# Second block's experts: the down products of step q-1 stand between the gate products and the up products of step q, and their eviction goes ahead of the gate's

## The chip, the cores and the metric

One NeuronCore of a Trainium2 chip runs the whole program in one launch. The metric is the device time of that launch in microseconds (us); lower is better. TensorE is called PE, VectorE DVE, ScalarE ACT, GpSimd POOL and SyncE SP, as the profile does. SP computes nothing here: it reads small tables into registers and issues the DMAs that bring weights.

## What is computed

The reference runs two transformer blocks on 512 tokens of width 1024. The change is in the last part of the second one, a two-level mixture of 16 experts. Each token is routed to two of them:

```python
g_star = jnp.argmax(softmax(hf @ wg + bg), axis=-1)          # one of 4 groups
top_v, top_i = lax.top_k(softmax(e_sel), TOP_K)              # 2 of its 4 experts
a = jnp.einsum("nd,edf->nef", hf, w_gate)                    # 1024 -> 256
b = jnp.einsum("nd,edf->nef", hf, w_up)                      # 1024 -> 256
u = jax.nn.silu(a) * b * combine[..., None]
y = jnp.einsum("nef,efd->nd", u, w_down)                     # 256 -> 1024
```

All numbers are fp32. One expert has three matrices of 1 MiB (1.05 MB): gate, up, down.

## The kernel before

The kernel does only the products that the routing asks for. The 1024 (token, expert) pairs are sorted into blocks of 32 rows that belong to one expert, 48 blocks at most, and these are laid out as 4 columns of 12 steps. A step (`q`, 0 to 11; `NQUAD` is 12) takes one block of each column, so 128 rows; each column sits in its own strip of 32 columns of the PE array with its own weights. A column keeps one gate, one up and one down matrix in SBUF (`ring_jk[i][:, 0]`, `ring_jk[i][:, 1]`, `down_s[:, i]`), in one copy each. When a column comes to another expert, all three are loaded anew. In a step where the expert stays, the DMA is issued all the same, with a condition (`cond=changed`) that makes it move nothing. A table of wanted steps spreads the changes over the loop:

```python
BEGIN_STEP = ((0, 3, 4, 7), (0, 2, 5, 8), (0, 3, 6, 9), (0, 1, 5, 9))
```

On PE a step is a row of pieces, named here by letters: **G(q)** are the gate products (`gate_up(q, 0)`), **U(q)** the up products (`gate_up(q, 1)`), both on line 3081; **H(q)** are the two transposes of the hidden activations (`turn_hidden`, line 3070); **N(q)** is a thin product that names the rows of a later block (`name_rows`, line 2265 in this part); **X(q)** transposes gathered token rows for step q (`turn_rows`, line 3062); **D(q)** are the down products (`down`, line 3095). In this trace a group of "x64" on line 3081 is one G or one U, and "x32" on line 3095 one D. Written out by hand, the order of step q before is G(q), H(q-1), U(q), N(q+2), X(q+1), D(q-1). At the end, `join` (line 3108) folds the last two steps' results into the tokens.

ACT evicts the gate sums through SiLU (`silu`, line 1251), copies the transposed hidden activations (`hidden_turned`, line 1257), copies the two halves of the down sums (`y_out`, line 1264) and sends them to memory with four DMAs (line 1270). `silu(q)` waits for both halves of `gate_up(q)`. DVE multiplies SiLU by the up sums (`hidden`, line 2167), scales gathered rows (line 2160), and marks rows for a later step (`find_rows`, to line 2131). POOL gathers token rows from memory.

SP's queue is one list in program order, and the change doesn't touch it:

```python
for q in range(1, NQUAD + 1):
    ago = here
    if q < NQUAD:
        here = [block_of_step(q, i) for i in range(NSLOT)]      # lines 701, 702
        for half in range(2):
            sp.wait_ge(sem("gate_up_halves"), 2 * (q - 1) + half + 1)
            for i in range(NSLOT):
                load_half(i, half, *here[i])                    # line 693
    if q > 1:
        sp.wait_ge(sem("down_halves"), 2 * (q - 1))
    for i in range(1 if q == 1 else 0, NSLOT):
        load_down(i, *ago[i])                                   # line 697
```

So SP issues, for each q: the gate loads of step q once G(q-1) is done, the up loads of step q once U(q-1) is done, and after both the down loads of step q-1, once D(q-2) is done. `gate_up_halves` counts finished halves in PE's order and `down_halves` the finished halves of D.

Of the kernel before, what the change touches and what calls it, by code (L numbers as in the profile page):

```python
# [44 lines left out]
NQUAD = -(-((2 * T + E2 * (BLK - 1)) // BLK) // 4)  # L45
# [136 lines left out]
def build(nc, A, out):  # L182
    with ExitStack() as ctx:
# [5 lines left out]
        def sem(name):  # L189
            name = next((shared for shared, stages in SHARED.items() if name in stages), name)  # L190
            if name not in sems:
                sems[name] = ctx.enter_context(nc.semaphore(name))
            return sems[name]

        def reached(name, value):

            return sem(name), value + next((stages[name] for stages in SHARED.values() if name in stages), 0)
# [596 lines left out]
        def _(act):  # L794
# [452 lines left out]
            def silu(q):  # L1247
                act.wait_ge(sem("gate_up_halves"), 2 * (q + 1))
                if q:
                    act.wait_ge(sem("q_hid"), q)  # L1250
                act.activation(sgb, PS[2 + q % 2][:, 0:FF], ACT.Silu).then_inc(sem("b_silu"), 1)

            def hidden_turned(q):
                act.wait_ge(sem("q_turn_h"), q + 1)
                if q:
                    act.wait_ge(sem("down_halves"), 2 * q)
                act.activation(hbT, PS[5][:, 0:FF].rearrange("p (i s) -> p i s", i=2), ACT.Copy).then_inc(sem("q_hidT"), 1)

            def y_out(q):
                if q >= 2:  # L1260
                    act.wait_ge(sem(f"y_out{q % 2}"), 16 * NSLOT * (q // 2))
                for half in range(2):
                    act.wait_ge(sem("down_halves"), 2 * q + half + 1)
                    act.activation(ybuf[q % 2][:, 512 * half:512 * (half + 1)], PS[6 + half][:, :], ACT.Copy).then_inc(sem("q_y"), 1)
                if q in LATE:
                    return
                act.wait_ge(sem("q_y"), 2 * (q + 1))
                by_step = y_rows.rearrange("(c q r) d -> q c r d", c=NSLOT, q=NQUAD)
                for c in range(NSLOT):
                    act.dma_start(by_step[q, c], ybuf[q % 2][BLK * c:BLK * (c + 1), :]).then_inc(sem(f"y_out{q % 2}"), 16)  # L1270

            for q in range(NQUAD):
                if q:
                    hidden_turned(q - 1)
                silu(q)
                if q:
                    y_out(q - 1)
            hidden_turned(NQUAD - 1)
            y_out(NQUAD - 1)
            act.activation(small[:, 43:44], small[:, 40:41], ACT.Sqrt)  # L1280
# [972 lines left out]
        def _(pe):  # L2253
# [784 lines left out]
            def name_rows(q):  # L3038
                pe.wait_ge(sem("row_hits"), q)
                if q > 1:  # L3040
                    pe.wait_ge(sem("row_ids"), q - 1)
                product(PS[4][:, q:q + 1], [(row_hits[:, t, :], token_id[:, t:t + 1]) for t in range(TT)]).then_inc(sem("ids_mm"), 1)
# [12 lines left out]
            def turn_rows(q):  # L3055
                pe.wait_ge(sem(f"rows_in{q % 4}"), 16 * (q // 4 + (1 if q % 4 else 0)))
                for i in range(2):
                    if q:
                        pe.wait_ge(sem("q_xb"), 2 * (q - 1) + i + 1)
                    for k in range(4):  # L3060
                        c = 128 * (4 * i + k)
                        ins = nc.tensor.transpose(PS[i][:, 128 * k:128 * (k + 1)], rows_in[q][:, c:c + 128], ident)  # L3062
                    ins.then_inc(sem("q_turn_x"), 1)

            def turn_hidden(q):
                pe.wait_ge(sem("q_hid"), q + 1)
                if q:
                    pe.wait_ge(sem("q_hidT"), q)
                for f in range(2):
                    ins = nc.tensor.transpose(PS[5][:, 128 * f:128 * (f + 1)], hb[:, 128 * f:128 * (f + 1)], ident)  # L3070
                ins.then_inc(sem("q_turn_h"), 1)

            def gate_up(q, half):
                pe.wait_ge(sem(f"half{half}_in"), 16 * (4 * (q + 2) - 1))
                n = slice(FF * half, FF * half + FF)
                for k in range(KD):
                    if half == 0 and k == KD // 2:
                        pe.wait_ge(sem("q_xb"), 2 * q + 2)
                    for i in range(4):
                        r = slice(BLK * i, BLK * (i + 1))  # L3080
                        ins = nc.tensor.matmul(PS[2 + q % 2][r, n], xb[q % 2][:, k, r], ring_jk[i][:, half, k, :],  # L3081
                                               start=(k == 0), stop=(k == KD - 1), tile_position=(0, BLK * i))
                ins.then_inc(sem("gate_up_halves"), 1)

            def down(q):
                pe.wait_ge(sem("down_in"), 16 * (4 * (q + 2) - 1))
                pe.wait_ge(sem("q_hidT"), q + 1)
                if q:
                    pe.wait_ge(sem("q_y"), 2 * q)
                for half in range(2):  # L3090
                    for f in range(2):
                        c = 1024 * f + 512 * half
                        for i in range(4):
                            r = slice(BLK * i, BLK * (i + 1))
                            ins = nc.tensor.matmul(PS[6 + half][r, :], hbT[:, f, r], down_s[:, i, c:c + 512], start=(f == 0), stop=(f == 1), tile_position=(0, BLK * i))  # L3095
                    ins.then_inc(sem("down_halves"), 1)

            def turn_late(i):
                pe.wait_ge(*reached("late_hits", 2))
                if i:  # L3100
                    pe.wait_ge(*reached("late_rows", i))
                for t in range(TT):
                    ins = nc.tensor.transpose(PS[4][:, 128 * t:128 * (t + 1)], late_hits[i][:, t, :], ident)
                ins.then_inc(sem("late_mm"), 1)

            def join(i, t):
                for half in range(2):
                    ins = nc.tensor.matmul(PS[2 * t + half][:, :], late_rows[i][:, 128 * t:128 * (t + 1)], ybuf[LATE[i] % 2][:, 512 * half:512 * (half + 1)],
                                           start=(i == 0), stop=(i == 1))
                    if i == 1:  # L3110
                        ins.then_inc(sem("join_mm"), 1)
# [5 lines left out]
            for q in range(NQUAD):  # L3117
                pe.wait_ge(sem("q_xb"), 2 * q + 1)
                if q >= 2:
                    pe.wait_ge(sem("q_hid"), q - 1)  # L3120
                gate_up(q, 0)
                if q:
                    turn_hidden(q - 1)
                gate_up(q, 1)
                if q + 2 < NQUAD:
                    name_rows(q + 2)
                if q + 1 < NQUAD:
                    turn_rows(q + 1)
                if q in (9, 10):
                    pe.wait_ge(sem("row_ids"), NQUAD - 1)  # L3130
                    turn_late(q - 9)
                if q:
                    down(q - 1)
            turn_hidden(NQUAD - 1)
            pe.wait_ge(*reached("late_rows", 2))
            pe.wait_ge(sem("q_xb"), 2 * NQUAD)
            pe.wait_ge(sem("q_y"), 2 * (LATE[0] + 1))
            join(0, 0)
            down(NQUAD - 1)
            join(0, 1)  # L3140
            pe.wait_ge(sem("q_y"), 2 * NQUAD)
# [23 lines left out]
```

## Time and profile before

| | |
|---|---|
| median of 3 runs | 1757.11 us (1755.73 to 1759.38) |
| the profiled execution, its own time | 1754.61 us |
| its span, first to last instruction | 1752.8 us |
| PE busy in the span | 1681.6 us (96%) |
| mean granted TensorE clock | 0.992 |
| expert loop, first G to last D | 1546.15 to 1730.30 us |
| moved by SP's queue in 1540 to 1752 us | 46.14 MB |

Times in the rows below are from the span's start. The last number of a row "x64" is a count of machine instructions: an fp32 matmul of this kernel is two of them. In brackets stands how long the engine had been idle before the row, and what ended that. A row's own duration runs to the modelled end of its last matmul, which overlaps the next row by some 0.1 to 0.2 us, so the length of a piece is best read from one row's start to the next one's.

### The profile page before, as it was taken

What the parts mean: (1) busy time and instruction counts of PE and PEld (TensorE: products, weight loads), DVE (VectorE), ACT (ScalarE), POOL (GpSimd) and SP (SyncE); (2) the same over time, 40 slices, a digit from 0 to 9 for tenths busy, and PEclk for the clock granted to TensorE, in tenths of its full rate; (3) what the DMA queues carried; (4) which work ended last, traced back from release to release, by engine and by line L of the source; (5) the groups of instructions that cost most, each with busy time, mean ns of one, the idle gap of its engine ahead of it and who ended that gap; (6) DMA issues with size and microseconds to landing.
All of it is one profiled execution on the core that took longest, in us unless ns stands there. A gap on an engine that the chain in (4) does not pass through costs nothing. (4 is left out here: it accounts for less than half of the span.)

```text
span 1752.8 us, 21522 instructions
## 1 busy us (share of the span) xinstructions
PE 1681.6 (96%) x8621; PEld 943.5 (54%) x8621; DVE 723.6 (41%) x1333; ACT 402.5 (23%) x742; POOL 21.7 (1%) x29
## 2 busy tenths in 40 slices
PE   7999999999999999999999999999999998998887
PEld 4576565568876443444344334444488664454443
DVE  4645423666545011011101217975762514442414
ACT  5112113543132110100010031116631022311112
POOL 0000000000000000000000000000000000000001
PEclk9999999999999999999999999999999999999999
DMA  9421276111325999999999961311122131278885
GB/s 367 154 78 48 97 258 221 48 49 49 144 97 198 416 417 426 423 419 420 427 421 420 421 237 36 109 48 49 49 96 84 61 144 72 117 259 337 343 303 180
DMA packets 90286, 374.38 MB, mean 214 GB/s; under 512 B 10380, under 2 KB 11740, under 8 KB 75100
## 3 DMA queue, kind: packets, MB, share of 16 engines
q1 hardware_dynamic: 82652, 350.16, 51.0%
q10 hardware_dynamic: 4496, 12.07, 1.8%
q0 software_dynamic: 3056, 11.01, 1.8%
q8 instruction: 57, 0.93, 0.2%
q14 instruction: 25, 0.20, 0.0%
HBM read 466.54 MB, written 10.49 MB: 272 GB/s over the span
## 5 line engine op out<-in xcount | busy, mean ns | idle before, releaser
L2265 PE MATMUL bank<-H,weight_slots 128*128 128x512 f32 (+1 forms) x704 | 280.4, 555 | 1.0 <-ACT H L815 1.0
L2265 PEld LDWEIGHTS bank<-H,weight_slots 128*128 128x128 f32 x704 | 132.9, 190 | 144.0 <-issue 140.5
L2701 PE MATMUL bank<-weight_slots,SM 128*64 128x512 f32 x640 | 143.9, 595 | 9.4 <-DMA weight_slots<-in_w_up_e 9.4
L2373 PE MATMUL bank<-R,weight_slots 128*128 128x256 f32 x560 | 124.1, 380 | 0.0
L2373 PEld LDWEIGHTS bank<-R,weight_slots 128*128 128x128 f32 x560 | 105.8, 190 | 16.0 <-issue 1.9
L2731 PE MATMUL bank<-weight_slots,SM 128*64 128x512 f32 x384 | 112.0, 594 | 0.6 <-DMA weight_slots<-in_w_down_e 0.6
L3081 PE MATMUL bank<-weight_slots,SM 128*32 128x256 f32 x1536 | 93.9, 399 | 17.2 <-DMA weight_slots<-in_expert_w_gate 9.1
L2265 PE MATMUL bank<-R 128*128 128x128 f32 (+2 forms) x784 | 101.8, 282 | 4.3 <-ACT R L1197 2.0
L2701 PEld LDWEIGHTS bank<-weight_slots,SM 128*64 128x64 f32 x640 | 45.4, 137 | 104.2 <-issue 84.1
L1791 DVE TENSOR_TENSOR R<-SM,bank 128x512 f32<-128x512 f32 x16 | 11.0, 688 | 217.4 <-PE bank L2701 217.4
L2265 PEld LDWEIGHTS bank<-R 128*128 128x128 f32 x784 | 92.7, 192 | 8.7 <-issue 2.9
L3081 PEld LDWEIGHTS bank<-weight_slots,SM 128*32 128x32 f32 x1536 | 52.2, 115 | 58.2 <-issue 23.0
L1845 DVE SCALAR_TENSOR_TENSOR R<-R,vec 128x512 f32<-128x512 f32 x120 | 79.8, 737 | 0.0
L2731 PEld LDWEIGHTS bank<-weight_slots,SM 128*64 128x64 f32 x384 | 35.3, 137 | 69.4 <-issue 69.4
L2373 PE MATMUL bank<-H,weight_slots 128*128 128x256 f32 x304 | 67.9, 380 | 0.0
L2373 PEld LDWEIGHTS bank<-H,weight_slots 128*128 128x128 f32 x304 | 57.6, 190 | 8.2 <-issue 0.4
L2701 PE MATMUL bank<-R,SM 128*64 128x512 f32 x256 | 57.8, 592 | 0.7 <-ACT SM L1003 0.7
L2672 PE MATMUL bank<-R 128*128 128x512 f32 x128 | 57.0, 598 | 1.0 <-DVE R L1802 1.0
L2265 PE MATMUL bank<-R,weight_slots 128*128 128x512 f32 x128 | 55.5, 593 | 0.8 <-DVE R L2002 0.8
L2265 PE MATMUL bank<-weight_slots,H 128*128 128x512 f32 x128 | 55.7, 593 | 0.0
L2731 PE MATMUL bank<-H,SM 128*64 128x512 f32 x120 | 53.0, 594 | 0.0
L1781 DVE SCALAR_TENSOR_TENSOR xT<-bank,mods,xT 128x512 f32<-128x512 f32 x64 | 48.0, 751 | 9.9 <-PE bank L2672 3.9
(519 smaller groups left out, 2099.5 us busy)
## 6 DMA issues: line engine op xcount, KB each, us to landing
weight_slots<-in_expert_w_gate SPq DMA_DIRECT2D x51, 1024.0 KB
weight_slots<-in_expert_w_up SPq DMA_DIRECT2D x51, 1024.0 KB
R<-in_expert_w_down SPq DMA_DIRECT2D x51, 1024.0 KB
weight_slots<-in_w_up_e SPq DMA_DIRECT2D x24, 2048.0 KB, 17.3
weight_slots<-in_w_down_e SPq DMA_DIRECT2D x24, 2048.0 KB, 23.7
weight_slots<-in_w_in SPq DMA_DIRECT2D x18, 2048.0 KB, 9.7
weight_slots<-in_w_gate_e SPq DMA_DIRECT2D x16, 2048.0 KB, 17.0
weight_slots<-in_w_ada SPq DMA_DIRECT2D x12, 2048.0 KB, 10.7
```

The source lines that it names most:

```text
L1781: nc.vector.scalar_tensor_tensor(out=xT[:, j, :], in0=PS[4 + j % 4][:, :], scalar=mods[:, 40 + j, 0:1], in1=xT[:, j, :], op0=ALU.mult, op1 ...
L1791: nc.vector.tensor_tensor(hid[:, e, :], sg[:, e, :], PS[2 * e + 1][:, :], ALU.mult).then_inc(sem("hid_v"), 1)
L1845: nc.vector.scalar_tensor_tensor(out=cT[:, k, :], in0=u_pad[:, k, tap:tap + T], scalar=v("dw_w", KH * tap + k), in1=cT[:, k, :], op0=ALU.m ...
L2265: ins = nc.tensor.matmul(dst, lhsT, rhs, start=(i == 0), stop=(i == len(pairs) - 1))
L2373: ins = nc.tensor.matmul(bank_half(name, i, half)[:, TC * tile:TC * (tile + 1)], lhs[:, kk, m:m + 128], rhs[:, kk, :], start=(begins and k ...
L2672: nc.tensor.matmul(PS[4 + j % 4][:, :], ypair[:, 128 * j:128 * (j + 1)], GT, start=True, stop=True).then_inc(sem("sc_mm"), 1)
L2701: ins = nc.tensor.matmul(b[64 * half:64 * half + 64, :], xs[:, 4 * rows + k, 64 * e:64 * e + 64], w[k][:, 512 * half:512 * half + 512], st ...
L2731: ins = nc.tensor.matmul(PS[6 + half][64 * e:64 * e + 64, :], hidT[:, e, k, 64 * rows:64 * rows + 64], w[e][k][:, 512 * half:512 * half + ...
L3081: ins = nc.tensor.matmul(PS[2 + q % 2][r, n], xb[q % 2][:, k, r], ring_jk[i][:, half, k, :], start=(k == 0), stop=(k == KD - 1), tile_posi ...
```

## The change

Two lists of calls are put in another order; no instruction is added or removed. On PE, U(q) goes from its place behind H(q-1) to the end of the step, behind D(q-1): the new order is G(q), H(q-1), N(q+2), X(q+1), D(q-1), U(q). Behind the loop, H(11) goes from ahead of `join(0, 0)` to behind it. On ACT, `y_out(q-1)` goes ahead of `silu(q)`.

```diff
@@ ACT
             for q in range(NQUAD):
                 if q:
                     hidden_turned(q - 1)
+                    y_out(q - 1)
                 silu(q)
-                if q:
-                    y_out(q - 1)
             hidden_turned(NQUAD - 1)
             y_out(NQUAD - 1)
@@ PE
                 gate_up(q, 0)
                 if q:
                     turn_hidden(q - 1)
-                gate_up(q, 1)
                 if q + 2 < NQUAD:
                     name_rows(q + 2)
                 if q + 1 < NQUAD:
@@
                     turn_late(q - 9)
                 if q:
                     down(q - 1)
-            turn_hidden(NQUAD - 1)
+                gate_up(q, 1)
             pe.wait_ge(*reached("late_rows", 2))
             pe.wait_ge(sem("q_xb"), 2 * NQUAD)
             pe.wait_ge(sem("q_y"), 2 * (LATE[0] + 1))
             join(0, 0)
+            turn_hidden(NQUAD - 1)
             down(NQUAD - 1)
```

The first place is PE, step 3 (its G and U write bank3, D(2) writes bank6 and bank7). Lines of the changed kernel are one lower. Before:

```order
L3081 MATMUL bank3<-weight_slots,SM 32x256 x32
L3070 MATMUL bank5<-const,R7 128x128 x2
L3081 MATMUL bank3<-weight_slots,SM 32x256 x32
L2265 MATMUL bank4<-const,SM 128x1 x4
L3062 MATMUL bank0<-const,xT 128x128 x4
L3062 MATMUL bank1<-const,xT 128x128 x4
L3095 MATMUL bank6<-R14,R7 32x512 x8
L3095 MATMUL bank7<-R14,R7 32x512 x8
```

Now, the same place:

```order
L3080 MATMUL bank3<-weight_slots,SM 32x256 x32
L3069 MATMUL bank5<-const,R7 128x128 x2
L2264 MATMUL bank4<-const,SM 128x1 x4
L3061 MATMUL bank0<-const,xT 128x128 x4
L3061 MATMUL bank1<-const,xT 128x128 x4
L3094 MATMUL bank6<-R14,R7 32x512 x8
L3094 MATMUL bank7<-R14,R7 32x512 x8
L3080 MATMUL bank3<-weight_slots,SM 32x256 x32
```

The second L3081 row, U(3), has moved from the third place to the last, behind both halves of D(2).

The second place is ACT in the same part of the loop: SiLU is L1251, the copy of the turned hidden activations L1257, the copies of the down sums L1264, their DMAs L1270. Before:

```order
L1257 ACTIVATE R<-bank 128x256
L1251 ACTIVATE R<-bank 128x256
L1264 ACTIVATE R<-bank 128x512 x2
L1270 DMA y_rows<-R 32x1024 x4
L1257 ACTIVATE R<-bank 128x256
L1251 ACTIVATE R<-bank 128x256
```

Now:

```order
L1257 ACTIVATE R<-bank 128x256
L1264 ACTIVATE R<-bank 128x512 x2
L1270 DMA y_rows<-R 32x1024 x4
L1251 ACTIVATE R<-bank 128x256
L1257 ACTIVATE R<-bank 128x256
L1264 ACTIVATE R<-bank 128x512 x2
```

SiLU (L1251) now stands behind the copies and the four DMA issues of the down results of the step before.

## Rows read from the trace of the kernel before

**Rows 1.** Who waited for whom, the whole expert loop, TensorE on transfers

```profile
PE bank L3081 <- DMA weight_slots<-in_expert_w_gate: 9.1, 4, 3.5
PE bank L3081 <- DMA weight_slots<-in_expert_w_up: 7.2, 3, 4.1
PE bank L3095 <- DMA R<-in_expert_w_down: 2.7, 2, 1.7
```

**Rows 2.** Timeline of PE, step 4: start us, us, engine, line, operation [idle before]

```profile
1599.51 3.64 PE L3095 MATMUL bank<-R 128*32 128x512 f32 x32
1602.96 3.64 PE L3081 MATMUL bank<-weight_slots,SM 128*32 128x256 f32 x64
1606.53 0.44 PE L3070 MATMUL bank<-const,R 128*128 128x128 f32 x2
1606.90 3.66 PE L3081 MATMUL bank<-weight_slots,SM 128*32 128x256 f32 x64
1610.49 1.05 PE L2265 MATMUL bank<-const,SM 128*128 128x1 f32 x8
1611.40 1.07 PE L3062 MATMUL bank<-const,xT 128*128 128x128 f32 x8
1612.43 3.64 PE L3095 MATMUL bank<-R 128*32 128x512 f32 x32
```

**Rows 3.** Timeline of PE, four of the places where it waited

```profile
1592.31 5.35 PE L3081 MATMUL bank<-weight_slots,SM 128*32 128x256 f32 x64 [4.12 <-DMA weight_slots<-in_expert_w_up]
...
1660.62 5.34 PE L3095 MATMUL bank<-R 128*32 128x512 f32 x32 [1.01 <-DMA R<-in_expert_w_down]
...
1682.38 6.45 PE L3081 MATMUL bank<-weight_slots,SM 128*32 128x256 f32 x64 [3.52 <-DMA weight_slots<-in_expert_w_gate]
...
1709.48 3.64 PE L3095 MATMUL bank<-R 128*32 128x512 f32 x32 [1.71 <-DMA R<-in_expert_w_down]
```

**Rows 4.** Timeline of SP's queue, issues of expert loads

```profile
1575.63 2.07 SPq L693 DMA_DIRECT2D weight_slots<-in_expert_w_gate  x4
...
1603.21 1.11 SPq L697 DMA_DIRECT2D R<-in_expert_w_down  x4
...
1609.30 1.40 SPq L693 DMA_DIRECT2D weight_slots<-in_expert_w_gate  x4
...
1650.34 1.16 SPq L697 DMA_DIRECT2D R<-in_expert_w_down  x4
...
1698.95 1.26 SPq L697 DMA_DIRECT2D R<-in_expert_w_down  x4
```

**Rows 5.** SP's queue in 1562.3:1576.3, 1576.3:1593.3, 1593.3:1611.5: packets, MB, share

```profile
q1 hardware_dynamic: 435, 3.16, 62.6%
q1 hardware_dynamic: 710, 5.22, 80.4%
q1 hardware_dynamic: 583, 4.21, 60.5%
```

**Rows 6.** Stretches: engines busy (count), granted clock, DMA share, GB/s

```profile
1588.00:1592.00 4.00, 0.19 (x2) 0.00 (x0) 0.00 (x0) 0.38 (x1) 0.00 (x0) 1.00 1.03 424
1592.00:1598.00 6.00, 5.69 (x68) 3.09 (x68) 0.00 (x0) 0.27 (x1) 0.00 (x0) 0.72 0.64 269
```

**Rows 7.** Timeline of PE, start of the loop and its end

```profile
1550.32 3.66 PE L3081 MATMUL bank<-weight_slots,SM 128*32 128x256 f32 x64 [0.51 <-DMA weight_slots<-in_expert_w_up]
...
1726.66 3.64 PE L3095 MATMUL bank<-R 128*32 128x512 f32 x32
...
1733.70 10.57 PE L3108 MATMUL bank<-R,SM 128*128 128x512 f32 x24 [1.49 <-ACT R L1264]
```

**Rows 8.** Timeline of ACT and DVE in step 1

```profile
1563.93 0.39 ACT L1251 ACTIVATE R<-bank 128x256 f32<-128x256 f32 x1 [3.24 <-PE bank L3081]
...
1566.59 0.61 DVE L2167 TENSOR_TENSOR R<-R,bank 128x256 f32<-128x256 f32 x1
...
1568.71 0.69 DVE L2131 TENSOR_TENSOR SM<-SM 128x512 f32<-128x512 f32 x1
```
## The prediction

> **What bounds the kernel now.** I read the waits of the expert loop first. There TensorE stands still for transfers only: 9.1 us for gate loads, 7.2 us for up loads, 2.7 us for down loads, 19.0 us in all [rows 1]. Everything else in the loop is PE at work, so PE sets the pace, held up by SP's queue in some places. Then the timeline of PE, for the length of a step without a wait [rows 2]: G 3.57 us (1602.96 to 1606.53), H 0.37, U 3.59, N 0.91, X 1.03, D 3.45 (1599.51 to 1602.96). That is 12.9 us a step.
>
> Then the queue. It moves 3.16, 5.22 and 4.21 MB in three stretches that follow each other [rows 5]: 3, 5 and 4 matrices of 1.05 MB. This fits the reference's routing with the table of wanted steps, from which I worked out how many columns change expert in steps 0 to 11: 1, 1, 1, 2, 1, 1, 2, 1, 1, 2, 1, 0. The cycle of step 2 is G2, U2, D1 (3 loads); that of step 3 has two gates, two ups and D2 (5); that of step 4 has G4, U4 and two of D3 (4). So the places where PE waits are those where two columns change [rows 3]: U(3) at 1592.31, D(6) at 1660.62, G(9) at 1682.38, D(9) at 1709.48.
>
> How long is it from the issue of a group of loads to the products that need them? I call it T(n), for n matrices one behind the other. T(4): SP issues the gates of step 3 at 1575.63 [rows 4], and U(3), which needs two gates and two ups, starts at 1592.31 [rows 3]: 16.7 us. T(2): D(6) was issued at 1650.34 and started at 1660.62 (10.3); D(9) at 1698.95 and 1709.48 (10.5); D(3) was issued at 1603.21 and started without waiting at 1612.43, so 9.2 or less [rows 2 to 4]. I take T(2) = 9.6, between 9.2 and 10.3 and nearer the lower, because the two long ones were issued into a queue that was still moving something. Then a matrix more costs (16.7 - 9.6) / 2 = 3.6 us, and T(3) = 13.2, T(1) = 6.0. The bytes bound the 3.6 from below: at the 424 GB/s of 1588 to 1592 [rows 6] a matrix takes 2.5 us.
>
> **The change, part by part.** No instruction is added, so PE's 12.9 us stay. What changes is who waits for which load.
>
> *D(q-1) loses its cover.* SP issues up(q) and then down(q-1), in this order, when U(q-1) is done. Before, down(q-1) could go out when D(q-2) was done and was needed after G, H, U, N and X: 9.5 us later, and up(q) ahead of it in the queue had been issued still earlier. Now D(q-2) is done before U(q-1), so SP is held by U(q-1), and both loads go out 0.1 us after its end. PE reaches D(q-1) after G(q), H, N, X: 3.57 + 0.37 + 0.91 + 1.03 = 5.9 us. It needs matrices that stand behind all of up(q). With T(2) it starts at 0.1 + 9.6 = 9.7, with T(3) at 13.3 us. So D waits 3.8 us where up(q) and down(q-1) are two matrices (q = 1, 2, 5, 8) and 7.4 us where they are three (q = 3, 4, 6, 7, 9, 10).
>
> *U(q) gains cover, G(q) keeps its own.* up(q) lands ahead of down(q-1), so U never waits: the 7.2 us go. Gates: SP reads its tables between the down loads and the next gates, about 5 us (1603.21 + 1.11 to 1609.30 [rows 4]). gate(q+1) so goes out 0.1 + 0.9 + 1.1 + 5.0 = 7.1 us after U(q-1), and G(q+1) starts 16.8 us after it where D waited for two (two gates then have to follow: down has landed at 9.7, two more are 7.2, so 16.9: just in time), and 20.4 us where it waited for three (one gate follows: 13.3 + 3.6). The 9.1 us of gate waits go too, and the 2.7 of D are inside the new waits.
>
> *Sum.* From the end of U(q-1) to the end of U(q) it is 0.1 + T(n) + 3.45 + 3.6: 16.75 us for n = 2 (4 times, 67.0), 20.35 for n = 3 (6 times, 122.1). At q = 11 no up is loaded, the one down goes out behind four empty issues (0.9) and N and X are missing: 0.1 + 0.9 + 6.0 + 7.05 = 14.1. Together 203.2 us.
>
> *The clock.* In 1592 to 1598 the granted clock was 0.72, a mean of full (2.4 GHz) and half (1.2 GHz) [rows 6], and U(3) took 5.35 us in place of 3.66 behind a wait of 4.1 us; G(9) took 6.45 behind 3.5 us; D(9) kept 3.64 behind 1.7 us [rows 3]. Six waits of 7.4 us should mostly be followed by half clock, 1.7 us each; I take five: 8.5. The waits of 3.8 I leave at nothing. From no drop (0) to six at G(9)'s price (6 x 2.8 = 16.8).
> The Trainium skill (TensorE: Matmul & The Clock Gate, HAM oscillation) tells of a kernel in which every block of matmuls behind a transfer wait started cold, each time. By that all ten waits would cost, 17 us in place of 8.5; here U(3), G(9) and D(6) agree with it, D(9) does not [rows 3].
>
> *Start and end.* U(0) waited for its load until 1550.32 [rows 7]. G(0) ends 0.5 us before that, N and X follow for 1.9, so U(0) now starts at 1551.7 with its load landed, and ends at 1555.3. U(11) then ends at 1555.3 + 203.2 + 8.5 = 1767.0. Behind it stand join(0, 0) (4 machine instructions; 24 of this kind take 10.57 us [rows 7], so 1.8), H 0.4 and ACT's copy with its hops, 0.8: D(11) starts at 1770.0. Before it started at 1726.66 [rows 7]. That is +43.3. The tail gives something back, since PE stood 1.49 us for ACT in it [rows 7] and the gathered results now come long before the joins: -2.0, between 0 and -2.6. Net **+41.3 us** on the profiled execution's own 1754.61 us: 1795.9. That execution lies 2.5 us under the median of the runs, 1757.11, so the median should be **1798 us**.
>
> A check by another way: waits now 4 x 3.8 + 6 x 7.4 + (7.1 - 3.9) = 62.8, plus 8.5 of clock, 71.3. Before 19.0 of waits and about 8 of clock (rows of 5.3 to 6.5 us in place of 3.6). Difference 44, as above.
>
> **What I cost at nothing.** N(q+2) needs marks that DVE makes behind `hidden`: SiLU 0.39, product 0.61, three more operations to 1569.40, 2.8 us from the product's start [rows 8], so about 3.4 us after U; PE comes to it after 3.9. Were DVE later, PE would lose nothing at first, for it stands 3.8 or 7.4 us before D anyway. SiLU now stands behind the copy of D's second half (0.6) and four DMA issues (some 2 us), 2.8 us after D's end, while U takes 3.6: hidden by U, 0 to 0.5 us if the issues take 3, and again in front of H, which comes a G later. The gathers of rows keep a lead of a whole step.
>
> **Rivals.**
> 1. *Faster: the loads are quick enough, only U's and G's waits go.* T(n) was measured in a crowded queue; now it stands empty between bursts. At 2.5 us a matrix and a start of 2.4 (9.6 - 2 x 3.6), T(2) is 7.4 and T(3) 9.9: sum 4 x 14.55 + 6 x 17.05 + 13.0 = 173.5, no clock drop, D(11) at 1731.8, +3 after the tail. It needs T(3) below about 9.6 to end before 1757. With T(2) 6.8 and T(3) 9.0 it is 4 x 13.95 + 6 x 16.15 + 12.7 = 165.4, D(11) at 1723.7, -5.0 with the tail, and the time **1752**. For it: 424 GB/s was reached. Against: over whole bursts a matrix took 3.6, since slices of gathers and of y_rows go along. 0.06.
> 2. *Small loss.* Loads between 2.5 and 3.0 us: T(2) 8.2, T(3) 11.1, sum 4 x 15.35 + 6 x 18.25 + 13.4 = 184.3, no drops, D(11) at 1742.6: **1771**. 0.06; the lower half of it is within 0.2% of before.
> 3. *Gates late too.* G(3), G(6), G(9) are just in time by the count above. With 4.2 us a matrix (T(2) 10.5, T(3) 14.7) down lands at 10.6, two gates at 19.0, G is due at 17.65: 1.4 more, three times; sum 4 x 17.65 + 6 x 21.85 + 14.4 + 4.2 = 220.3, clock 16.8, D(11) at 1795.4: **1824**. 0.08.
>
> **How the numbers follow.** Forecast 0.80: 1798, by itself from 1775 (3.05 us a matrix, half way to the bound, no drops: T(2) 8.5, T(3) 11.6, sum 188.6, D(11) at 1746.9, +18 after the tail) to 1820. The range 1772 to 1820 leaves out rival 1, most of rival 2 and of rival 3, under 0.2. A measurement here tells 0.2% (3.5 us) from no change. Faster 0.06, the same 0.03, slower 0.91.
>
> **What would show it.** Right: in the waits of the loop, the down loads are the longest of PE's waits, eleven times, about 60 us in all, 7 us in six of them; up and gate loads hardly appear; SP issues up and down right behind each other at the end of U; steps of 16.8 and 20 to 22 us. G or U waiting for loads by more than 5 us, or D by less than 3 in the three-matrix steps, would show a step wrong. The prediction fails if loads in an empty queue land much faster than 3.6 us each, or if the clock stays full behind all waits.

## The result, and the profile after

The changed kernel takes 1797.21 us (median of 4 runs, 1789.48 to 1798.16), the kernel before on the same chip 1757.09 us (4 runs, 1755.73 to 1759.38). The ratio is 1.0225, interval 1.0206 to 1.0243. The forecast was 1798. Direction, mechanism and size came out, but the size did so because several terms that were off cancelled each other; the section on the prediction goes through them.

The page of the changed kernel's profiled execution (its own time 1797.32 us; mean granted clock 0.979, before 0.992):

```profile
span 1795.5 us, 21522 instructions
...
PE 1693.1 (94%) x8621; PEld 944.9 (53%) x8621; DVE 724.3 (40%) x1333; ACT 402.7 (22%) x742; POOL 21.6 (1%) x29
```

PE ran the same 8621 matmuls and was busy 11.5 us longer with them (before 1681.6): some of them took longer. The rest of the 42.7 us by which the span grew is idle time. Whom PE waited for in the loop, 1546 to 1776 us (us in total, times, longest):

```profile
PE bank L3094 <- DMA R<-in_expert_w_down: 50.3, 11, 6.9
...
PE bank L3080 <- DMA weight_slots<-in_expert_w_gate: 1.7, 2, 0.9
```

Against [rows 1]: down loads go from 2.7 us in two places to 50.3 in eleven, gate loads from 9.1 to 1.7, up loads from 7.2 to no row at all. One round of it in PE's timeline, from U(2) and G(3) to U(3) and G(4) (start us, us, engine, line, operation, idle before it):

```profile
1590.04 7.08 PE L3080 MATMUL bank<-weight_slots,SM 128*32 128x256 f32 x128
1597.05 0.44 PE L3069 MATMUL bank<-const,R 128*128 128x128 f32 x2
1597.32 0.95 PE L2264 MATMUL bank<-const,SM 128*128 128x1 f32 x8
1598.13 1.07 PE L3061 MATMUL bank<-const,xT 128*128 128x128 f32 x8
1605.67 5.03 PE L3094 MATMUL bank<-R 128*32 128x512 f32 x32 [6.46 <-DMA R<-in_expert_w_down]
1610.52 7.08 PE L3080 MATMUL bank<-weight_slots,SM 128*32 128x256 f32 x128
```

SP's queue in the same round:

```profile
1593.73 1.47 SPq L693 DMA_DIRECT2D weight_slots<-in_expert_w_up  x4
1595.30 0.85 SPq L697 DMA_DIRECT2D R<-in_expert_w_down  x4
1600.90 1.41 SPq L693 DMA_DIRECT2D weight_slots<-in_expert_w_gate  x4
1614.22 0.84 SPq L693 DMA_DIRECT2D weight_slots<-in_expert_w_up  x4
```

U(2) and G(3) are one block of 128 matmuls. U(2) ends half way through it; the up and down loads go out at 1593.73 and 1595.30, right behind each other. By 1599.2 PE has done G(3), H(2), N and X, and all that is left is D(2), whose matrices are the last of what was issued. It waits 6.46 us. SP's next issue, up(4) at 1614.22, comes at the end of U(3), so the loads of the following round hang on the products that the wait delayed. The chain that ended last goes from one to the other (start us, us, what):

```profile
1593.73 0.33 SPq L693
...
1596.08 9.54 DMA R<-in_expert_w_down
...
1605.67 5.03 PE bank L3094 x32
...
1610.69 3.51 PE bank L3080 x64
```

Over 1545 to 1796 us the down loads alone are 36.0% of that chain.

**The clock.** D(2) took 5.03 us, not 3.64. The stretches around it (us; engines busy; then granted clock, DMA share, GB/s):

```profile
1604.00:1606.00 2.00, 0.33 (x4) 0.20 (x8) 0.00 (x0) 0.00 (x0) 0.00 (x0) 0.50 1.03 418
...
1608.00:1612.00 4.00, 4.00 (x52) 1.51 (x48) 0.00 (x0) 1.19 (x2) 0.00 (x0) 0.94 0.00 0
```

The clock is at half (1.2 GHz) when the loads land, with 418 GB/s moving to the end of the wait, and goes back to full (2.4 GHz) during D. All ten of D(0) to D(9) are slow (5.03 to 6.49 us). Two of them, and D(10), which is not:

```profile
1641.88 5.34 PE L3094 MATMUL bank<-R 128*32 128x512 f32 x32 [2.48 <-DMA R<-in_expert_w_down]
...
1664.16 6.49 PE L3094 MATMUL bank<-R 128*32 128x512 f32 x32 [6.87 <-DMA R<-in_expert_w_down]
...
1759.19 3.64 PE L3094 MATMUL bank<-R 128*32 128x512 f32 x32 [1.86 <-DMA R<-in_expert_w_down]
```

The ten durations sum to 54.9 us against 36.4 at full clock: 18.5 us. The kernel before had such blocks too, four of them (5.35, 5.35, 5.34 and 6.45 us), 7.9 us in all. So the loss has two parts: waits for loads, 52.0 us against 19.0, and half clock, 18.5 against 7.9.

**One stall that is no transfer.** U(11), behind D(10), takes 7.5 us (1762.65 to 1770.14) in place of 3.6:

```profile
1762.65 2.74 PE L3080 MATMUL bank<-weight_slots,SM 128*32 128x256 f32 x24
1765.72 0.38 PE L3080 MATMUL bank<-weight_slots,SM 128*32 128x256 f32 x1 [0.33 <-issue]
...
1767.85 2.36 PE L3080 MATMUL bank<-weight_slots,SM 128*32 128x256 f32 x35 [0.33 <-issue]
```

It waits for nothing that the profile names. POOL's eight gathers of result rows run from 1756.5 to 1766.2 us.

**SiLU.** ACT behind D(2): two copies, the four result DMAs, issued from 1611.40 to 1613.14, then SiLU(3) at 1614.22. ACT was free 1.1 us before that and waited only for U(3) to end (the 2.86 us in the row count from the end of the copy). The cover that the forecast counted on is there:

```profile
1611.40 1.74 ACTq L1270 DMA_DIRECT2D y_rows<-R  x4
1614.22 0.38 ACT L1251 ACTIVATE R<-bank 128x256 f32<-128x256 f32 x1 [2.86 <-PE bank L3080]
```

### The profile page after: what moved, and what is told of

It reads as the page before. It is cut to its first block and busy times, and to the rows that moved or that the text cites. A ratio compares the mean times of both kernels' runs of the same rounds, so it can differ in the third digit from the quotient of the medians.

```text
span 1795.5 us, 21522 instructions
## 1 busy us (share of the span) xinstructions
PE 1693.1 (94%) x8621; PEld 944.9 (53%) x8621; DVE 724.3 (40%) x1333; ACT 402.7 (22%) x742; POOL 21.6 (1%) x29
## 5 line engine op out<-in xcount | busy, mean ns | idle before, releaser
L3094 PE MATMUL bank<-R 128*32 128x512 f32 x384 | 62.2, 806 | 50.8 <-DMA R<-in_expert_w_down 50.3
L3080 PE MATMUL bank<-weight_slots,SM 128*32 128x256 f32 x1536 | 88.2, 379 | 3.1 <-DMA weight_slots<-in_expert_w_gate 1.7
L3080 PEld LDWEIGHTS bank<-weight_slots,SM 128*32 128x32 f32 x1536 | 48.5, 110 | 45.1 <-issue 13.8
L2166 DVE TENSOR_TENSOR R<-R,bank 128x256 f32<-128x256 f32 x12 | 7.5, 622 | 150.8 <-ACT R L1251 150.8
L3094 PEld LDWEIGHTS bank<-R 128*32 128x32 f32 x384 | 14.4, 142 | 90.3 <-DMA R<-in_expert_w_down 52.9
## 6 DMA issues: line engine op xcount, KB each, us to landing
weight_slots<-in_w_ada SPq DMA_DIRECT2D x12, 2048.0 KB, 10.7
```

The lines of the kernel that those rows point to most:

```text
L2166: nc.vector.tensor_tensor(hb.rearrange("p (f m) -> p m f", f=2), sgb.rearrange("p (m f) -> p m f", f=2), PS[2 + q % 2][:, FF:2 * FF].rearr ...
```

## The experiments

The theory: D(q-1)'s matrices are issued only when U(q-1) ends, behind up(q), although PE now needs them before up(q). So what costs is the order in the queue against the order of use, and the half clock behind each wait is a second term. The rivals: the cost lies in the order of PE's or ACT's work itself, or in the bytes. Twelve kernels ran. All ratios are against the kernel before on the same chip: 1755.56 us (19 runs) for the first four, 1756.38 (23 runs) for the next four, 1756.82 (7 runs) for the last four. They are estimated from all the runs and are not exactly the quotients of the medians.

### 1. The queue in the order of use

Changed kernel; SP issues the down loads as soon as D(q-2) is done, ahead of the up loads:

```diff
-                    for half in range(2):
-                        sp.wait_ge(sem("gate_up_halves"), 2 * (q - 1) + half + 1)
-                        for i in range(NSLOT):
-                            load_half(i, half, *here[i])
+                    sp.wait_ge(sem("gate_up_halves"), 2 * (q - 1) + 1)
+                    for i in range(NSLOT):
+                        load_half(i, 0, *here[i])
                 if q > 1:
                     sp.wait_ge(sem("down_halves"), 2 * (q - 1))
                 for i in range(1 if q == 1 else 0, NSLOT):
                     load_down(i, *ago[i])
+                if q < NQUAD:
+                    sp.wait_ge(sem("gate_up_halves"), 2 * (q - 1) + 2)
+                    for i in range(NSLOT):
+                        load_half(i, 1, *here[i])
```

> The changed kernel with one edit on SP: the down loads of step q-1 are issued before the up loads of step q, as soon as D(q-2) is done, so that the queue has the order in which PE now uses the matrices. Theory A (D waits for loads that SP holds back until U(q-1) is done and puts behind up(q)): each load is again issued some 9.5 us before its use, the waits fall from 50 us to about the 19 us of the kernel before, the half clock to 4 places, 1757 us, between 1750 and 1764. Theory B (the new order costs on PE or ACT itself, as SiLU now stands behind the copies and DMA issues of the down sums): nothing changes on those engines, so 1790 to 1800.

Measured 1756.15 us (10 runs), ratio 1.0009, interval 0.9994 to 1.0024: the whole loss is gone. PE's waits:

```profile
PE bank L3083 <- DMA weight_slots<-in_expert_w_gate: 13.3, 4, 5.1
PE bank L3097 <- DMA R<-in_expert_w_down: 5.8, 3, 2.4
```

19.1 us again, as before the change (19.0); five blocks ran at half clock, where four were expected. The new order of PE and ACT costs nothing by itself; it costs through the queue. The edit moves two things at once, the moment at which the down loads go out and their place in the queue, and what each is worth alone was not tried. U(11) stalls here too, longer than in the changed kernel: its pieces, of which the first stands here with the join behind the last, stretch from 1718.81 to 1728.36 us, 9.6 in place of 3.6.

```profile
1718.81 3.05 PE L3083 MATMUL bank<-weight_slots,SM 128*32 128x256 f32 x47
...
1728.36 1.97 PE L3110 MATMUL bank<-R,SM 128*128 128x512 f32 x4 [0.34 <-issue]
```

### 2 and 3. One half of the change alone

`pe_only` is the changed kernel with ACT's old order, `act_only` the kernel before with ACT's new order:

```diff
                 if q:
                     hidden_turned(q - 1)
-                    y_out(q - 1)
                 silu(q)
+                if q:
+                    y_out(q - 1)
```

> The changed kernel with ACT's old order (SiLU of step q ahead of the eviction of the down sums of step q-1), PE's new one. Theory A: the loss comes from PE's order against SP's queue, so it stays: 1797 us, within 3. The copies of the down sums come a few us later, which D has 13 us to spare for. Theory B: most of the 40 us goes away, under 1775.

> The kernel before with ACT's new order alone; PE keeps U(q) ahead of D(q-1). SiLU of step q then has to wait until D(q-1) is done and evicted and its four DMAs are issued: SiLU at some 2.8 us after D's end, product at 3.9, while G(q+1) takes 3.57. Theory A: H waits 0.3 to 1 us, eleven times, 1757 + 5 = 1762 us, between 1758 and 1768. Theory B: near 1797.

`act_only`: 1758.07 us (10 runs), 1.0002 (0.9985 to 1.002), no change that can be measured, at the lower edge of what was expected. H does wait there for DVE's product of the late SiLU, as expected, but the total does not show it:

```profile
PE bank L3069 <- DVE R L2166: 6.5, 8, 2.4
```

`pe_only`: 1817.34 us (4 runs), 1.0353 (1.0324 to 1.0382), 20 us above the changed kernel: a miss. PE waits longer in ten of the eleven places, for the same loads (64.7 us in all, in the changed kernel 50.3):

```profile
PE bank L3095 <- DMA R<-in_expert_w_down: 64.7, 11, 8.2
```

ACT's queue and SP's in step 3 show what differs:

```profile
1617.74 0.38 ACT L1251 ACTIVATE R<-bank 128x256 f32<-128x256 f32 x1 [19.43 <-PE bank L3081]
...
1619.14 1.93 ACTq L1270 DMA_DIRECT2D y_rows<-R  x4
```

```profile
1617.74 0.84 SPq L693 DMA_DIRECT2D weight_slots<-in_expert_w_up  x4
1618.68 1.11 SPq L697 DMA_DIRECT2D R<-in_expert_w_down  x4
```

With the old order the copies and the four result writes (128 KB each) wait behind SiLU for the end of U, which is the moment at which SP issues up and down. In the changed kernel they left ACT at 1611.40, 2.8 us before SP's issue at 1614.22. Two readings were open: the writes take time from the loads (C), or the later copies hold up something of PE (D). Experiments 9 and 10 tell them apart. So ACT's half of the change is worth 20 us once PE's half is made, and nothing without it.

### 4. The wait without the drop of the clock

Changed kernel; PE fills part of each wait of D(0) to D(9) with matmuls on constants (3, 3, 7, 5, 2, 7, 7, 3, 6, 7 calls) into the bank that D then overwrites, ahead of the wait for the down loads. The wait for the copies out of that bank moves ahead with them and is left out of this cut:

```diff
+                if q < NQUAD - 2:
+                    keep_busy(PS[6], FILL[q])
                 pe.wait_ge(sem("down_in"), 16 * (4 * (q + 2) - 1))
```

> The changed kernel with idle matmuls (3, 3, 7, 5, 2, 7, 7, 3, 6, 7 of 0.86 us, constants, into D's own bank that D overwrites) between X(q+1) and the wait for down loads in D(0) to D(9), sized to end before the loads land. It tells what the half clock costs: the ten D took 54.9 us in place of 36.4. If PE kept its clock and the cycle is T(n) + D + U, nearly all of it comes back: 1797 - 15 = 1782 us, between 1778 and 1788. If the queue's pace bounds the loop by itself and the slow D only fills time, it stays at 1795 to 1799.

Measured 1784.33 us (4 runs), 1.0162 (1.0134 to 1.0191), 13 us below the changed kernel. D(2):

```profile
1594.61 6.17 PE L2271 MATMUL bank<-const 128*128 128x512 f32 x14
1600.71 3.64 PE L3097 MATMUL bank<-R 128*32 128x512 f32 x32
```

All ten are back at 3.64 us. The granted clock of 1557 to 1758 is 0.98 (the changed kernel's 1557 to 1770: 0.86). Of the 18.5 us, 5.5 did not come back in this count. Part is that D(10) now waited 5.3 us in place of 1.9 and took 5.29 in place of 3.64. The profile names "issue" for that wait, but the chain shows D(10)'s own load under way for most of it, in 6.26 us in place of 4.13, beside POOL's gathers of result rows, which run from 1740.2 us here:

```profile
1740.24 6.26 DMA R<-in_expert_w_down
1746.51 1.31 issue
```

So the half clock is worth at least 13 us to the changed kernel. That is not all loss: the kernel before has 7.9 us of it, so that some 11 of the 40 us are clock and the waits are the rest.

### 5 and 6. No loads at all

Both kernels with no column ever changing expert, so that no expert matrix is loaded in the loop (this leaves out the loading of all changed experts, and the products use the matrices already there):

```diff
-tensor_tensor(expert_change[:, :], expert_row, expert_prev, ALU.not_equal)
+tensor_tensor(expert_change[:, :], expert_row, expert_row, ALU.not_equal)
```

> The kernel before with no matrix loaded in the loop: the table of expert changes is made all zero, so every conditional load moves nothing and the columns keep their first experts' weights (the results of the second experts are therefore others). The waits for loads (19 us) and the half clock (8 us) of the loop must go: 1757 - 26 = 1731 us, between 1727 and 1736.

> The changed kernel with no matrix loaded in the loop, as in the other run without loads. Theory A (all of the loss is in the loads' timing): within 4 us of the kernel before without loads, so 1727 to 1736. Theory B (part of it is in the order itself, on PE or ACT): more than 10 us above it.

Before 1731.53 us (0.9864, 0.9824 to 0.9904), changed 1727.76 (0.9842, 0.9802 to 0.9883), 2 runs each. From D to D in the one and in the other:

```profile
1642.50 3.64 PE L3095 MATMUL bank<-R 128*32 128x512 f32 x32
...
1655.40 3.64 PE L3095 MATMUL bank<-R 128*32 128x512 f32 x32
```

```profile
1638.67 3.64 PE L3094 MATMUL bank<-R 128*32 128x512 f32 x32
...
1651.23 3.64 PE L3094 MATMUL bank<-R 128*32 128x512 f32 x32
```

12.90 against 12.56 us a step: the new order is even 0.34 us shorter, nearly half of it where U and G now run into each other (7.02 us for both in place of 3.60 + 3.57); the two medians' 3.8 us lie within their intervals. The loads cost the kernel before 24.9 us (1756.38 - 1731.53) and the changed one 69.5 (1797.21 - 1727.76). The order of the work is ruled out as a cost, on PE and on ACT.

### 7 and 8. The table reads moved in SP's queue

SP reads the experts of a step ahead of its gate loads, about 5 us. Both kernels read one step ahead instead: `down_first_reads` (experiment 1) behind the gate loads, `before_reads` (the kernel before) behind the up loads:

```diff
+            following = [block_of_step(1, i) for i in range(NSLOT)]
             for q in range(1, NQUAD + 1):
                 ago = here
+                here = following
                 if q < NQUAD:
-                    here = [block_of_step(q, i) for i in range(NSLOT)]
...
                             load_half(i, half, *here[i])
+                    following = [block_of_step(q + 1, i) for i in range(NSLOT)] if q + 1 < NQUAD else None
```

> The changed PE and ACT order with SP's down loads ahead of its up loads, and SP's table reads (5 us) moved: those of step q+1 stand behind the gate loads of step q, where SP waits for D(q-2) anyway, and no longer between the last loads of a step and the next gates. The kernel with the down loads first waited 13.3 us for gates in four places; its gates went out 2 to 3 us after G was done. If that lateness is what PE waits for, three or four waits shrink by 2.4 each and one half clock goes: 1756 - 9 = 1747, between 1743 and 1752. If the queue's transfer time sets them instead: 1754 to 1758.

> The kernel before with SP's table reads of step q+1 moved between its up loads of step q and its down loads of step q-1, where it waits for D(q-2). Gates go out some 2.7 us earlier, as soon as G is done. Same reasoning: 1757 - 7 = 1750, between 1745 and 1755; if transfer time sets the waits, 1755 to 1759.

`before_reads`: 1750.95 us (12 runs), 0.9964 (0.9944 to 0.9985), a small gain, but clear of the noise, and the only kernel here with all its loads and results that beats both. Its gates go out earlier (step 3's at 1572.17 us, before at 1575.63 [rows 4]), the waits fall from 19.0 us [rows 1] to 16.3, and two blocks in place of four run at half clock. The execution shown is one of the fastest of the twelve, 1746.10 us by its own time:

```profile
PE bank L3083 <- DMA weight_slots<-in_expert_w_up: 7.5, 4, 3.4
PE bank L3083 <- DMA weight_slots<-in_expert_w_gate: 5.3, 4, 2.7
PE bank L3097 <- DMA R<-in_expert_w_down: 3.5, 3, 1.7
```

`down_first_reads`: 1755.62 us (12 runs), 0.9998 (0.9983 to 1.0014), no gain: a miss. Its gate waits fell from experiment 1's 13.3 to 8.9 us and its down waits rose from 5.8 to 8.3. Earlier gates moved the wait to the next load in the queue. Why the kernel before gains from the same move and this one not was not tried.

### 9 and 10. Small result writes

The changed kernel and `pe_only`, each writing only 2 of every 32 result rows in the loop (the other rows are zeroed ahead of it):

```diff
-act.dma_start(by_step[q, c], ybuf[q % 2][BLK * c:BLK * (c + 1), :])
+act.dma_start(by_step[q, c][0:2, :], ybuf[q % 2][BLK * c:BLK * c + 2, :])
```

> The changed kernel with the down results' way to memory nearly empty: of each 32 rows only 2 are written (32 KB a step in place of 512 KB; the rest of the rows are zeroes written once ahead of the loop, so the output is another). Theory A with shared transfers (what is written to memory slows the loads in the same stretch): the writes go out some 3 us ahead of the loads here and mostly pass before, so T shrinks by 0.3 to 0.8 us, ten times, 1797 - 5 = 1792, between 1786 and 1797.

> The kernel with PE's new and ACT's old order, with the same small writes. That kernel came out 20 us above the changed one, against my expectation. Theory C (with ACT's old order the 512 KB of results are written 3.6 us later, together with the up and down loads that D waits for, and share the transfer engines with them): without the writes' bytes it falls to the changed kernel with small writes, within 4 us, so about 1793. Theory D (the later copies hold up ACT, PE or the queue by themselves): it stays above 1808.

Changed 1795.75 us (3 runs), 1.0228 (1.0205 to 1.0251), where the full writes had 1.0225: no gain that can be measured; `pe_only` 1801.04 us (3 runs), 1.0249 (1.0228 to 1.0269), with PE's waits for down loads down from 64.7 us to:

```profile
PE bank L3097 <- DMA R<-in_expert_w_down: 48.9, 11, 6.9
```

The gap of 20 us shrinks to 5. So it was the bytes of the writes in the stretch of the loads (C) for some three quarters. The 5 us that stay are a little more than the 4 that C allowed, and not clear of the noise: the two intervals overlap. In the changed kernel the writes leave before the loads; its waits at D(0) to D(9) fell only from 48.4 to 45.3 us, and D(10) waited 6.0 us in place of 1.9.

### 11. The gathers behind U(11)

Changed kernel; POOL waits for U(11) before it gathers:

```diff
             pool.wait_ge(sem("q_turn_x"), 2 * NQUAD)
+            pool.wait_ge(sem("gate_up_halves"), 2 * NQUAD)
```

> The changed kernel with one more wait on POOL: the eight gathers of results start when U(11) is done. In the changed kernel U(11) took 7.5 us in place of 3.6, with PE waiting for nothing that the profile shows (issue), while POOL issued these gathers. If the gathers are the cause (by their transfers or those of instructions beside them), U(11) takes 3.6 again and D(11) starts 4 us earlier; the end moves little, as the gathers are then 10 us later: 1793 to 1800. If it is the place in the program, U(11) still takes over 6 us.

1797.58 us (4 runs), 1.0243 (1.0219 to 1.0267): the total did not move. U(11) did, and so did the tail:

```profile
1757.10 3.64 PE L3081 MATMUL bank<-weight_slots,SM 128*32 128x256 f32 x64
...
1763.39 3.64 PE L3095 MATMUL bank<-R 128*32 128x512 f32 x32 [0.52 <-issue]
...
1770.71 10.57 PE L3108 MATMUL bank<-R,SM 128*128 128x512 f32 x24 [1.76 <-issue]
```

U(11) is back at 3.6 us. The stall goes with the gathers. But from D(11)'s start to the span's end it is now 29.8 us (1763.39 to 1793.2) in place of 22.6 (1772.86 to 1795.5): POOL issues the last gather at 1771.5, and DVE, which adds the gathered rows, waits for them:

```profile
DVE H L2202 <- DMA R<-y_rows,token_slot: 6.2, 1, 6.2
```

The 3.9 us are a real stall, but there is nothing to be had by moving the gathers this way.

### 12. The mirror image

The kernel before with experiment 1's queue: PE and ACT use up(q) before down(q-1), and SP issues down first.

> The mirror: PE and ACT as before the change, and SP with the down loads ahead of the up loads, so that now U(q) waits for loads that are held back until D(q-2) is done. PE reaches U(q) 4.0 us after D(q-2)'s end. With T(2) 8.6 and T(3) 11.8 as the changed kernel showed them, U waits 4.7 us four times and 7.9 us six times, 66 us, with half clock at each, 18; before it was 27: 1757 + 57 = 1814, between 1800 and 1825. If only the kernel's PE order mattered it would be 1757.

1819.89 us (3 runs), 1.0357 (1.0335 to 1.038), with

```profile
PE bank L3084 <- DMA weight_slots<-in_expert_w_up: 73.0, 11, 9.7
```

Now the up loads are the second ones to be issued and the first to be used, and PE waits for them eleven times. Together with experiment 1 this settles it: either order of PE is as fast as the other when the queue follows it (1756.15 against 1755.56), and either loses 40 to 63 us when it does not.

## Why the prediction was right, and where its terms missed

The path that it summed, from the end of U(0) to the start of D(11), came to 214.7 us in the forecast and 214.9 in the trace (1557.96 to 1772.86). Under that:

| term | forecast | measured | off |
|---|---|---|---|
| T(2), issue of up(q) to D(q-1), 4 times | 9.6 | 9.6, 8.7, 8.0, 8.2 | -3.9 |
| T(3), 6 times | 13.2 | 11.9, 10.4, 13.4, 12.2, 11.7, 11.2 | -8.4 |
| T(1), once | 6.0 | 4.95 | -1.0 |
| half clock in the D | 8.5 | 18.5 | +10.0 |
| U(11) | 3.6 | 7.5 | +3.9 |
| rest | | | -0.4 |

**Right.** Who waits for whom: eleven waits on down loads, none for up, gates 1.7 us; up and down issued together at U's end; two matrices in four rounds and three in six; the join and H ahead of D(11). SiLU stayed hidden. Rounds from one up issue, 0.1 us behind U's end, to the next were 16.8 to 18.4 us with two matrices and 19.7 to 23.5 with three, clock included; 16.8 and 20.4 were forecast without it. PE came to D 5.6 us after U's end (5.9).

**The load term was too long**, by 13.3 us over the loop. The step that was off is above all T(2) = 9.6: the mean of the four is 8.6, and this 1.0 us stands in all ten rounds. The price of one more matrix, 3.6 us from T(4) = 16.7, was off by less, as the mean T(3) - T(2) is 11.8 - 8.6 = 3.2 us: 0.4 in six rounds. Both had been taken in the kernel before from stretches in which ACT issued the four result writes right beside the loads (at 1582.94 for T(4), at 1650.97 and 1699.58 for D(6) and D(9)). In the new order the writes of a round go out ahead of its loads. Read the same way, from up issue to D's start, the mean T(2) and T(3) are 9.8 and 12.8 us in `pe_only`, where in all rounds but the first the writes go out with the loads, and 8.7 and 11.2 once these writes are small. So the forecast had priced loads with writes beside them (the 3.6 us apart, as a further matrix costs 3.0 in `pe_only` too), and the waits were 50.3 us and not 62.8.

**The clock term was too short**, by 10.0 us. The step that failed is "the waits of 3.8 I leave at nothing": those four, in fact 2.5 to 3.3 us long, were followed by D of 5.25, 5.03, 5.34 and 5.34 us, 6.4 us too long together. The other 3.6 us lie in the six long waits, of which five had been counted, at 1.7 us each: all six cost, 12.1 us together. Each of the ten cost 1.4 to 2.9 us. The Trainium skill (TensorE: Matmul & The Clock Gate, HAM oscillation) describes a kernel whose every block behind a transfer wait starts cold. The trace agrees with that for D(0) to D(9) and not for D(10) behind 1.86 us. The forecast had named 17 us for ten such blocks, against its own 8.5. D(9) of before [rows 3] had been given too much weight.

**U(11)'s stall was not foreseen**: +3.9 us. The forecast looked at the gathers only as something that the joins wait for.

**Start and end.** G(0) started at 1548.86 us, 2.7 later than before, in a part that the change does not touch; this is as much as the profiled execution of before lay under its median (2.5), and the forecast had added just that. From D(11)'s start to the span's end it took 22.6 us, before 26.1: -3.5, forecast -2.0, outside its 0 to -2.6. In the kernel before, the chain that ended last did not even pass through D(11). From 1715 us on it went through the result writes, the gathers and DVE's adding of the gathered rows:

```profile
1724.85 6.18 DMA R<-y_rows,token_slot
...
1731.06 1.28 DVE H L2203
```

In the changed kernel it goes through D(11) and the joins, so the 1.49 us that PE stood there before are not what that tail was made of. "PE's 12.9 us stay" was wrong by 0.34 us a step (experiments 5 and 6), which the sum by T does not contain.

**The rivals.** The faster one needed T(3) below 9.6 us; the shortest was 10.4. The small loss needed the loads at 2.5 to 3.0 us a matrix and no drop of the clock; the loads were not far from that, at 3.2, and the clock took it back. Late gates did not come: 1.7 us. A forecast with the right load term and its own clock term would have said 1785, one with the right clock term and its own loads 1808. The range of 1772 to 1820 was needed; the hit within 1 us was luck.

## What to carry to other kernels

When a consumer of loaded data is moved, move its load in the queue with it: a queue that is held by one wait issues everything behind that wait late, and what is issued last and used first stands in full view every time. Price a new wait with the clock behind it: here each of ten waits of 2.5 us or more cost 1.4 to 2.9 us on top. And look at what else moves bytes in the stretch where the loads run: four writes of 128 KB that started with the loads and not ahead of them were worth some 15 us.

## What the runs showed of the hardware that was not expected

- The length of a wait alone does not set the clock behind it. In the changed kernel 2.48 us were enough for a D of 5.34 us and 1.86 were not. In the kernel before U(6) kept full clock behind 2.61 us, and D(6) lost it behind 1.01 [rows 3]:

```profile
1641.13 3.66 PE L3081 MATMUL bank<-weight_slots,SM 128*32 128x256 f32 x64 [2.61 <-DMA weight_slots<-in_expert_w_up]
```

- PE can stand still for "issue", 0.3 to 0.8 us at a time, while POOL's gathers run: U(11) took 7.5 us in the changed kernel and 9.6 in that of experiment 1 in place of 3.6, and 3.6 with the gathers behind it. It isn't bound to U: without loads (experiment 5) the gathers ran from 1689.7 us beside D(10), which stood three times. In the kernel before they ran from 1721.1 to 1730.9 us beside D(10), D(11) and a join, without such a stall; why is open.

```profile
1695.34 1.07 PE L3095 MATMUL bank<-R 128*32 128x512 f32 x5 [0.35 <-issue]
```

- Loads that stand together in a queue cost 3.2 us for each further matrix of 1.05 MB and, as an estimate from the same means, some 2.2 us to start (8.6 - 2 x 3.2); single rounds differ by up to 3 us. At the 418 GB/s seen at the end of D(2)'s wait a matrix would take 2.5. The row gathers take a part: 10.7% of the transfer engines' time from 1593.7 to 1606 us, beside 79.3% for SP's queue.
